# First model's experts: the extra chunk places are refilled for every group of four experts, not for the second group alone

## The chip, the cores and the metric

The program runs on one core of one Trainium2 chip. The metric is the device time of one execution in microseconds (us), as the median of several executions. Five engines work side by side and wait for each other through semaphores: TensorE (PE in the profile, with its weight loads as PEld), VectorE (DVE), ScalarE (ACT), GpSimd (POOL) and SyncE (SP), which here only issues transfers. The transfers themselves run on 16 DMA engines.

## The reference

Two small transformer-like models run one after the other on 256 tokens of width 1024, each with two layers; the output of the first goes into the second. The change concerns only the mixture of experts of the first model, which stands at the end of each of its two layers:

```
xt = xn.reshape(T, D)                       # 256 tokens x 1024
group_w, group_id = top_k(softmax(xt @ w_group), 1)       # 8 groups of 4 experts
top_logits, local_id = top_k(in_group_logits, 2)          # 2 of the 4 experts
gates = group_w * softmax(top_logits)
# for each of the 32 experts e, for the tokens that chose it:
h = silu(xb @ w_gate[e]) * (xb @ w_up[e])   # 1024 -> 256
y = h @ w_down[e]                           # 256 -> 1024
# weighted with the gates and summed into the token's row, then h = h + y
```

All numbers are float32. Each expert has 3 MB of weights, so one layer's experts are 96 MB that have to be read from memory once, whatever tokens choose. The second model has a mixture of its own, with experts twice as large; it runs through the same function by another branch.

## The kernel before

**Chunks and the ring.** Weights come in chunks of 128 partitions x 4096 float32 (2 MB each, one transfer a chunk). `ring` holds `RING = 6` of them. Every chunk is used in a fixed order, TensorE counts finished chunks up in the semaphore `w_used`, and the arrival of chunk n in its ring place is counted by `w_loaded(slot)`.

**Quads and items.** The function `moe` works on a quad of four experts at a time, so 32 experts are 8 quads (`NQ`). In the first model a quad needs `per_turn = 6` chunks, exactly the ring: chunks 0 to 3 hold the gate and up weights, chunks 4 and 5 the down weights. Tokens are gathered into windows of 32 for each expert. One pass over a quad with one window for each expert is an item. A quad whose fullest expert has more than 32 tokens needs a second item, which reuses the same six chunks; so a chunk's place comes free only in the last item of its quad. How many items each quad needs is computed on the chip (the tables in `offs`, which SP, POOL and PE load into registers).

An item is, on TensorE: four chunks of gate and up products (L2026), then adding the previous item's result into the output (`combine`, L1985), gathering the next item's tokens (L1977), turning the hidden values and gate weights (L2037, L2041), and two chunks of down products (L2051). ScalarE and VectorE move results between these steps. The last item gathers nothing.

**Who loads what.** SP issues all weight transfers, in program order, so that a wait of SP holds back everything behind it. For quads 1 to 7 SP waits, chunk by chunk, until the last item of the quad before has used the place, and then issues the chunk for it (`fetch`, L1916).

**The extra places.** Three more chunk places, `extra[spots[0..2]]`, lie in `arena`. They are filled before or at the start of the expert stage with chunks 0 to 2 of quad 1 (L838, L1921). GpSimd waits for all three and for the place in the ring, and then copies each from `extra` into `ring` (L2127); the copy counts `w_loaded` up by 16, as a transfer would. So for quad 1, and for it alone, SP fetches only chunks 3, 4 and 5.

**What follows.** Behind quad 7, SP issues the first six chunks of the next layer (`load_early`, L209) into the places as quad 7's chunks are used. After the first model's layer 0 comes `project1` of layer 1 (L498 on TensorE), after its layer 1 comes `final_norm1` and then `project2` of the second model (L1017).

Of the kernel before, what the change touches and what calls it, by code (L numbers as in the profile page):

```python
# [45 lines left out]
RING = 6  # L46
# [68 lines left out]
EXTRA1, EXTRA2 = 3, 4  # L115
# [4 lines left out]
def build(nc, dram, out):  # L120
    ctx = ExitStack()
    with ctx:
        def sb(name, shape, dt=F32):
            return ctx.enter_context(nc.sbuf_tensor(name, shape, dt))
# [3 lines left out]
        def sem(name):  # L128
            s = owners[-1].enter_context(nc.semaphore(name))
            layer_sems.append(s)  # L130
            return s
# [11 lines left out]
        ring = sb("ring", [P, RING, SLOT])  # L143
# [13 lines left out]
        offs = sb("offs", [P, 112], I32)  # L157
# [22 lines left out]
        def ar(at, *shape, n=P):  # L180
            size = int(np.prod(shape))
            v = arena[0:n, at:at + size]
            if len(shape) == 2:
                v = v.rearrange("p (a b) -> p a b", a=shape[0])
            if len(shape) == 3:
                v = v.rearrange("p (a b c) -> p a b c", a=shape[0], b=shape[1])
            return v
# [5 lines left out]
        def place(n):  # L193
            return (n + base[0]) % RING

        def w_loaded(s):
            return sets[turn[0]]["loaded"][s]

        def w_used():
            return sets[turn[0]]["used"]  # L200
# [7 lines left out]
        def load_early(sp, n, at, src, width=SLOT):  # L208
            sp.dma_start(ring[:, at, 0:width], src).then_inc(sets[1 - turn[0]]["loaded"][n], 16)  # L209
# [8 lines left out]
        def vectors_early(sp, model, l, i):  # L218
            vec_in = sets[i]["vec_in"]
            if model == 1:  # L220
                parts = ((vec[:, 0:N1], "vec1"), (row[:, 0:HEADS], "row1"), (small[:], "small1"))
            else:
                parts = ((vec[:, 0:N2], "vec2"), (row[:, 0:R2_N], "row2"), (small[:, 0:SMALL2], "small2"))
            for dest, name in parts:
                sp.dma_start(dest, dram[name][l]).then_inc(vec_in, 16)

        def first_chunks(model, l):
            if model == 1:
                return [(dram["w_rest1"][l], KT * REST)] + [(dram["w_in1"][l, n], SLOT) for n in range(3)] + [(dram["w_o1"][l, n], SLOT) for n in range(2)]
            return [(dram["w_in2"][l, n], SLOT) for n in range(RING)]  # L230
# [1611 lines left out]
        NQ = NE // QUAD  # L1842
        ROUNDS = T // WIN
        ITEMS = NQ + 2 * T // WIN
# [9 lines left out]
        extra = [ar(5632 + SLOT * i, SLOT) for i in range(4)]  # L1854
        RANK_AT, GATE_AT, LOADS_AT, QUAD_AT, LAST_AT = (i * (ITEMS + 1) for i in range(5))

        def moe(tag, feed, n0, f, extra_in, early, ng, gain, shift, gate_col, after):
# [4 lines left out]
            per_turn = 3 * QUAD * f // MW  # L1862
# [8 lines left out]
            extras = EXTRA1 if shared else EXTRA2  # L1871
            spots = (0, 1, 3) if shared else (0, 1, 2, 3)
            held = 0 if shared else EXTRA2
            kept = per_turn - held
            r0 = n0 - held
# [24 lines left out]
            def slot(n):  # L1900
                return (r0 + n) % RING

            def items(eng):
                return eng.value_load(meta[0:1, 0:1], min_val=NQ, max_val=ITEMS)
# [7 lines left out]
            with nc.Block() as block:  # L1912
                @block.sync
                def _(sp):
                    def fetch(q, n):
                        sp.dma_start(ring[:, place(r0 + n), :], feed(q, n)).then_inc(w_loaded(slot(n)), 16)  # L1916

                    for e in range(extras):
                        if e in early:
                            continue  # L1920
                        sp.dma_start(extra[spots[e]], feed(1, e) if shared else feed(0, kept + e)).then_inc(extra_in, 16)  # L1921
                    for n in range(RING, kept):
                        sp.wait_ge(w_used(), n0 + n - RING + 1)
                        sp.dma_start(ring[:, place(n0 + n), :], feed(0, n)).then_inc(w_loaded((n0 + n) % RING), 16)
                    sp.wait_ge(tables_ready, 1)
                    if after:
                        vectors_early(sp, *after, 1 - turn[0])

                    if per_turn == RING:
                        for q in range(1, NQ):  # L1930
                            last_item = sp.value_load(offs[0:1, LAST_AT + q - 1:LAST_AT + q], min_val=0, max_val=ITEMS * per_turn)
                            for n in range(EXTRA1 if q == 1 else 0, RING):
                                sp.wait_ge(w_used(), last_item + (n0 + n + 1))
                                fetch(q, n)
                        past_end = sp.value_load(offs[0:1, LAST_AT + NQ - 1:LAST_AT + NQ], min_val=0, max_val=ITEMS * per_turn) + per_turn
                    else:
                        n_items = items(sp)
                        q = sp.value_load(offs[0:1, QUAD_AT + 1:QUAD_AT + 2], min_val=0, max_val=NQ - 1)
                        for n in range(per_turn):
                            sp.wait_ge(w_used(), per_turn + (n0 + n - RING + 1) - (held if n < RING else 0))  # L1940
                            fetch(q, n)
                        with sp.Fori(2, n_items) as it:
                            q = sp.value_load(offs[0:1, bass.ds(QUAD_AT + it, 1)], min_val=0, max_val=NQ - 1)
                            for n in range(per_turn):
                                sp.wait_ge(w_used(), it * per_turn + (n0 + n - RING + 1))
                                fetch(q, n)
                        past_end = n_items * per_turn
                    if after:
                        ahead = first_chunks(*after)
                        for n in range(RING):  # L1950
                            sp.wait_ge(w_used(), past_end + (n0 + n - RING + 1))
                            load_early(sp, n, place(r0 + n), *ahead[n])
# [163 lines left out]
                @block.gpsimd  # L2116
                def _(pool):
                    nc.gpsimd.memset(gate_tab[:, NE * TT:(NQ + 1) * QUAD * TT], 0.0)
                    nc.gpsimd.memset(gwT, 0.0)
                    nc.gpsimd.memset(Yw, 0.0).then_inc(gwT_ready, 1)  # L2120
                    if shared:
                        pool.wait_ge(tables_ready, 1)
                        last_item = pool.value_load(offs[0:1, LAST_AT:LAST_AT + 1], min_val=0, max_val=ITEMS * per_turn)
                        for n in range(EXTRA1):
                            pool.wait_ge(extra_in, 16 * extras)
                            pool.wait_ge(w_used(), last_item + (n0 + n + 1))
                            nc.gpsimd.tensor_copy(ring[:, place(r0 + n), :], extra[spots[n]]).then_inc(w_loaded(slot(n)), 16)  # L2127

                @block.vector
                def _(dve):  # L2130
# [165 lines left out]
        for l in range(L):  # L2296
            with ExitStack() as stack:
# [5 lines left out]
                extra_in = sem("extra_in")  # L2303
# [5 lines left out]
        for l in range(L):  # L2309
            with ExitStack() as stack:  # L2310
# [5 lines left out]
                extra_in = sem("extra_in")  # L2316
# [83 lines left out]
```

## Time and profile before

| | |
|---|---|
| median of 3 executions | 2487.49 us (2485.6 to 2492.65) |
| profiled execution, its own time | 2486.36 us |
| span of the profiled execution | 2484.3 us |
| mean granted TensorE clock | 0.928 of full speed |
| PE busy | 2032.2 us (82%) |
| DVE busy | 631.6 us (25%) |
| ACT busy | 377.3 us (15%) |
| POOL busy | 76.6 us (3%) |
| transfers | 779.34 MB, mean 314 GB/s |

The span runs from the first to the last instruction of the core; the time contains a little more than the span (2.1 us). The first model's expert stage lies at 155 to 375 us (layer 0) and at 522 to 762 us (layer 1) of the span. The busy share of an engine is an average over all stages. What an expert stage waits for has to be read from that stretch alone.

### The profile page before, as it was taken

The page shows a single profiled execution, that of the slowest core. Times are in us where ns is not written, and L with a number is a line of the kernel's source. Part 1 is how long each engine was busy: PE and PEld are TensorE (multiplying, and loading weights), DVE is VectorE, ACT ScalarE, POOL GpSimd, SP SyncE. Part 2 cuts the span into 40 slices and gives each one's busy share as a digit, 9 for nine tenths or more (in the row PEclk, how much of TensorE's full clock was granted, in tenths as well). Part 3 has the DMA queues.
Part 4 walks back from the last instruction along what each step waited for, and adds up shares of the span by engine and source line. Part 5 has one row for each costly group of instructions (what it writes and reads, how often), then busy time and mean ns, then how long its engine had stood idle before and what let it go on. Part 6 is the DMA issues. An engine that isn't in the chain of part 4 may idle for free. (4 is left out here: it accounts for less than half of the span.)

```text
span 2484.3 us, 33657 instructions
## 1 busy us (share of the span) xinstructions
PE 2032.2 (82%) x14228; PEld 1287.2 (52%) x14229; DVE 631.6 (25%) x1483; ACT 377.3 (15%) x817; POOL 76.6 (3%) x104
## 2 busy tenths in 40 slices
PE   7997779998768999999866666689999998666665
PEld 6573336674334788888422222148888873222222
DVE  4551115631112345464200000022541121000001
ACT  2520002511002121101100000021211020000001
POOL 0210000210000001000000000000000000000000
PEclk9999989999998999999887888899999999888888
DMA  8569999449997331497999999963312379999997
GB/s 352 232 259 428 428 428 374 164 170 379 429 428 318 119 136 70 173 404 292 381 428 428 429 428 429 427 274 136 136 37 102 136 321 428 428 429 428 429 428 302
DMA packets 55841, 779.34 MB, mean 314 GB/s; under 512 B 6840, under 2 KB 7096, under 8 KB 8120
## 3 DMA queue, kind: packets, MB, share of 16 engines
q1 hardware_dynamic: 55736, 777.82, 75.3%
q8 instruction: 80, 1.31, 0.2%
q14 instruction: 25, 0.20, 0.0%
HBM read 776.75 MB, written 1.05 MB: 313 GB/s over the span
## 5 line engine op out<-in xcount | busy, mean ns | idle before, releaser
L2026 PE MATMUL bank<-ring,xnT 128*32 128x512 f32 x3136 | 484.6, 755 | 312.1 <-DMA ring<-in_w_exp 311.9
L2026 PEld LDWEIGHTS bank<-ring,xnT 128*32 128x32 f32 x3136 | 101.9, 125 | 680.5 <-DMA ring<-in_w_exp 358.2
L2051 PE MATMUL bank<-ring,arena 128*32 128x512 f32 x1440 | 172.2, 616 | 70.8 <-DMA ring<-in_w_exp 36.6
L1023 PE MATMUL bank<-xnT,ring 128*128 128x256 f32 x960 | 210.7, 379 | 0.0
L2223 DVE TENSOR_TENSOR arena<-bank,arena 128x256 f32<-128x256 f32 (+1 forms) x33 | 18.3, 553 | 726.6 <-PE bank L2026 523.9
L1023 PEld LDWEIGHTS bank<-xnT,ring 128*128 128x128 f32 x960 | 181.6, 190 | 28.4 <-issue 4.5
L1709 PE MATMUL bank<-xnT,ring 128*128 128x256 f32 x768 | 173.6, 379 | 0.0
L1709 PEld LDWEIGHTS bank<-xnT,ring 128*128 128x128 f32 x768 | 145.9, 190 | 21.5 <-issue 1.9
L1985 PEld LDWEIGHTS bank<-arena,xnT 128*128 128x128 f32 x592 | 112.5, 196 | 60.0 <-issue 40.7
L1985 PE MATMUL bank<-arena,xnT 128*128 128x256 f32 x592 | 141.7, 393 | 0.0
L2051 PEld LDWEIGHTS bank<-ring,arena 128*32 128x32 f32 x1440 | 48.5, 111 | 170.2 <-issue 72.5
L1977 PE MATMUL bank<-arena 128*128 128x128 f32 x1056 | 127.8, 281 | 0.4 <-DVE arena L2134 0.4
L1977 PEld LDWEIGHTS bank<-arena 128*128 128x128 f32 x1056 | 126.8, 197 | 2.5 <-DVE arena L2134 0.8
L251 DVE SCALAR_TENSOR_TENSOR arena<-arena 128x1024 f32<-128x1024 f32 x96 | 112.6, 1221 | 30.6 <-DMA arena<-in_w_ada 30.1
L2099 ACT ACTIVATE arena<-bank 128x256 f32<-128x256 f32 (+1 forms) x33 | 16.1, 487 | 510.1 <-PE bank L2026 510.1
L1017 PE MATMUL bank<-ring,xnT 128*128 128x512 f32 x192 | 85.9, 610 | 6.4 <-ACT xnT L375 6.4
L1716 PE MATMUL bank<-arena,ring 128*128 128x256 f32 x384 | 90.7, 379 | 0.0
L1716 PEld LDWEIGHTS bank<-arena,ring 128*128 128x128 f32 x384 | 73.0, 190 | 9.9
L2234 DVE COPY xnT<-bank 128x512 f32<-128x512 f32 x33 | 22.8, 691 | 217.2 <-PE bank L2051 217.2
L2080 ACT ACTIVATE xnT<-bank,mod,gains 128x128 f32<-128x128 f32 x64 | 24.1, 456 | 328.1 <-PE bank L1977 328.1
L1017 PEld LDWEIGHTS bank<-ring,xnT 128*128 128x128 f32 x192 | 37.6, 197 | 53.9 <-issue 51.8
L498 PE MATMUL bank<-ring,xnT 128*128 128x512 f32 (+1 forms) x128 | 56.9, 598 | 6.5 <-DMA ring<-in_w_rest 4.2
(439 smaller groups left out, 2009.0 us busy)
## 6 DMA issues: line engine op xcount, KB each, us to landing
ring<-in_w_exp SPq DMA_DIRECT2D x274, 2048.0 KB, 25.6
arena<-in_w_ada SPq DMA_DIRECT2D x24, 2048.0 KB, 11.7
ring<-in_w_in SPq DMA_DIRECT2D x20, 2048.0 KB, 25.9
ring<-in_w_merge SPq DMA_DIRECT2D x18, 2048.0 KB, 8.0
arena<-in_w_exp SPq DMA_DIRECT2D x14, 2048.0 KB, 15.8
ring<-in_w_o SPq DMA_DIRECT2D x8, 2048.0 KB, 11.7
ring<-in_w_conv SPq DMA_DIRECT2D x6, 2048.0 KB, 7.9
ring<-in_w_rest SPq DMA_DIRECT2D x2, 1696.0 KB, 19.3
```

Source lines behind the costliest of these rows:

```text
L251: last = nc.vector.scalar_tensor_tensor(w, w, 1.0, c, ALU.mult, ALU.mult, accum_out=mod_sums[:, l, 4 * ch + j:4 * ch + j + 1])
L498: last = nc.tensor.matmul(o[:, 0:width], xnT[:, k, P * t:P * t + P], w[:, k, :], start=k == 0, stop=k == KT - 1)
L1017: last = nc.tensor.matmul(o[:, 0:MW], xnT[:, k, P * (not first):P * (not first) + P], w[:, k, :], start=k == 0, stop=k == KT - 1)
L1023: last = nc.tensor.matmul(o[:, T * j:T * j + T], w[:, k, col:col + P], xnT[:, k, :], start=k == 0, stop=k == KT - 1)
L1709: last = nc.tensor.matmul(bank[m % 8][:, 0:T], w[:, k, P * (d % 4):P * (d % 4) + P], xnT[:, k, :], start=k == 0, stop=k == KT - 1)
L1716: last = nc.tensor.matmul(bank[m % 8][:, T:2 * T], w[:, k, P * d:P * d + P], ys[i][:, k, :], start=k == 0, stop=k == MT - 1)
L1977: last = nc.tensor.matmul(gather_banks[d // 4][:, P * (d % 4):P * (d % 4) + P], xtok[:, t, P * d:P * d + P], onehot[:, t, :], start=t == 0 ...
L1985: last = nc.tensor.matmul(bank[d // 2][:, T * (d % 2):T * (d % 2) + T], Yw[:, P * d:P * d + P], gwT, start=False, stop=ready is not None, ...
L2026: last = nc.tensor.matmul(o[rows(e), :], Xw[:, k, rows(e)], w[:, at:at + MW], start=k == 0, stop=k == KT - 1)
L2051: last = nc.tensor.matmul(o[rows(e), :], hidT[:, j, rows(e)], w[:, at:at + MW], start=j == 0, stop=j == ft - 1)
L2080: last = nc.scalar.activation(Xw[:, d, :], at_d, ACT.Identity, scale=gain[:, d:d + 1], bias=shift[:, d:d + 1])
L2234: nc.vector.tensor_copy(Yw[:, 0:MW], y0_bank[:, :]).then_inc(y0_taken, 1)
```

## The change

For q from 1 to 7, SP's order becomes: chunk 3 of quad q; then, as GpSimd's copies of quad q free the extra places, chunks 0 to 2 of quad q + 1 into the extra places (not for the last quad); then chunks 4 and 5 of quad q. GpSimd's copies now run for each of the seven quads, the first three chunks of each, when all three have arrived in `extra` and the ring's places are free. Nothing else changes: TensorE's, ScalarE's and VectorE's programs have the same rows with other line numbers. Every chunk is still transferred once; 18 more chunks a layer take the way through an extra place and are copied by GpSimd. The second model's experts take the other branches and keep their order.

```diff
@@ SyncE, in moe()
                     if per_turn == RING:
                         for q in range(1, NQ):
                             last_item = sp.value_load(offs[0:1, LAST_AT + q - 1:LAST_AT + q], min_val=0, max_val=ITEMS * per_turn)
-                            for n in range(EXTRA1 if q == 1 else 0, RING):
+                            sp.wait_ge(w_used(), last_item + (n0 + EXTRA1 + 1))
+                            fetch(q, EXTRA1)
+                            for n in range(EXTRA1 if q + 1 < NQ else 0):
+                                sp.wait_ge(w_loaded(slot(n)), 16 * ((r0 + n) // RING + 1) + 16 * q)
+                                sp.dma_start(extra[spots[n]], feed(q + 1, n)).then_inc(extra_in, 16)
+                            for n in range(EXTRA1 + 1, RING):
                                 sp.wait_ge(w_used(), last_item + (n0 + n + 1))
                                 fetch(q, n)
@@ GpSimd, in moe()
                         pool.wait_ge(tables_ready, 1)
-                        last_item = pool.value_load(offs[0:1, LAST_AT:LAST_AT + 1], min_val=0, max_val=ITEMS * per_turn)
-                        for n in range(EXTRA1):
-                            pool.wait_ge(extra_in, 16 * extras)
-                            pool.wait_ge(w_used(), last_item + (n0 + n + 1))
-                            nc.gpsimd.tensor_copy(ring[:, place(r0 + n), :], extra[spots[n]]).then_inc(w_loaded(slot(n)), 16)
+                        for q in range(1, NQ):
+                            last_item = pool.value_load(offs[0:1, LAST_AT + q - 1:LAST_AT + q], min_val=0, max_val=ITEMS * per_turn)
+                            pool.wait_ge(extra_in, 16 * extras * q)
+                            for n in range(EXTRA1):
+                                pool.wait_ge(w_used(), last_item + (n0 + n + 1))
+                                nc.gpsimd.tensor_copy(ring[:, place(r0 + n), :], extra[spots[n]]).then_inc(w_loaded(slot(n)), 16)
```

In SP's program, at the first two quads after quad 0 of layer 0, there stood before (`ring<-in_w_exp` is a chunk into its ring place, `REGISTER_ALU` belongs to the wait for `w_used` ahead of it, `TENSOR_LOAD offs` reads the quad's entry of the table):

```order
L1931 TENSOR_LOAD offs
L1931 ISA x2
L1933 REGISTER_ALU
L1916 DMA ring<-in_w_exp 128x4096
L1933 REGISTER_ALU
L1916 DMA ring<-in_w_exp 128x4096
L1933 REGISTER_ALU
L1916 DMA ring<-in_w_exp 128x4096
L1931 TENSOR_LOAD offs
L1931 ISA x2
L1933 REGISTER_ALU
L1916 DMA ring<-in_w_exp 128x4096
```

and stands now (`arena<-in_w_exp x3` are the three refills of the extra places):

```order
L1931 TENSOR_LOAD offs
L1931 ISA x2
L1932 REGISTER_ALU
L1916 DMA ring<-in_w_exp 128x4096
L1936 DMA arena<-in_w_exp 128x4096 x3
L1938 REGISTER_ALU
L1916 DMA ring<-in_w_exp 128x4096
L1938 REGISTER_ALU
L1916 DMA ring<-in_w_exp 128x4096
L1931 TENSOR_LOAD offs
L1931 ISA x2
L1932 REGISTER_ALU
```

The three refills, which belong to the next quad, have moved in between chunk 3 and chunks 4 and 5 of this quad, and for quads 2 to 7 the three transfers into ring places 0 to 2 are gone from the head of the group.

On GpSimd, a layer's expert stage ended before with three copies; now this piece stands seven times, once for each quad from 1 to 7:

```order
L2129 TENSOR_LOAD offs
L2129 ISA x2
L2132 REGISTER_ALU
L2133 COPY ring<-arena 128x4096
L2132 REGISTER_ALU
L2133 COPY ring<-arena 128x4096
L2132 REGISTER_ALU
L2133 COPY ring<-arena 128x4096
```

So 18 copies a layer are new, each between the arrival of a chunk in `extra` and its use by TensorE.

## Rows read from the trace of the kernel before

**Rows 1.** The page: what the DMA engines moved, in 40 slices of 62.1 us.

```profile
GB/s 352 232 259 428 428 428 374 164 170 379 429 428 318 119 136 70 173 404 292 381 428 428 429 428 429 427 274 136 136 37 102 136 321 428 428 429 428 429 428 302
```

**Rows 2.** Groups by line, 160 to 380 us and 525 to 765 us: busy, mean ns | idle before.

```profile
L2026 PE MATMUL bank<-ring,xnT 128*32 128x512 f32 x512 | 72.7, 702 | 40.3 <-DMA ring<-in_w_exp 40.2
...
L2026 PE MATMUL bank<-ring,xnT 128*32 128x512 f32 x576 | 79.0, 685 | 42.0 <-DMA ring<-in_w_exp 41.9
```

**Rows 3.** Windows over the steady part: busy of each engine, PEclk, DMA share, GB/s.

```profile
210.00:370.00 160.00, 115.45 (x787) 55.81 (x788) 16.90 (x45) 12.79 (x36) 0.00 (x0) 0.90 1.01 428
590.00:735.00 145.00, 105.39 (x748) 51.57 (x740) 16.65 (x45) 12.77 (x36) 0.00 (x0) 0.92 1.01 429
```

**Rows 4.** Windows of 2 us at the end of quad 0, layer 0 and layer 1.

```profile
180.00:182.00 2.00, 0.84 (x12) 0.36 (x13) 1.81 (x6) 0.37 (x1) 2.00 (x1) 1.00 0.73 299
182.00:184.00 2.00, 2.00 (x24) 0.72 (x20) 1.29 (x1) 0.00 (x0) 1.02 (x1) 1.00 0.04 16
184.00:186.00 2.00, 1.98 (x20) 0.45 (x16) 0.69 (x1) 0.59 (x1) 0.00 (x0) 1.00 0.77 172
564.00:566.00 2.00, 2.00 (x21) 2.00 (x19) 0.14 (x1) 1.14 (x4) 0.30 (x1) 1.00 0.65 279
566.00:568.00 2.00, 0.84 (x11) 0.36 (x13) 1.65 (x6) 0.37 (x1) 0.00 (x0) 1.00 0.00 0
568.00:570.00 2.00, 2.00 (x25) 0.64 (x18) 0.00 (x0) 0.00 (x0) 0.00 (x0) 1.00 0.00 0
570.00:572.00 2.00, 1.98 (x24) 0.49 (x20) 0.69 (x1) 0.59 (x1) 0.00 (x0) 1.00 0.83 197
```

**Rows 5.** SP's transfers by time: start, duration, count (as many as are merged).

```profile
172.85 10.96 SPq L1916 DMA_DIRECT2D ring<-in_w_exp  x2
...
558.66 11.06 SPq L1916 DMA_DIRECT2D ring<-in_w_exp  x2
```

**Rows 6.** PE by time, layer 0: start, duration [idle before].

```profile
185.16 7.07 PE L2026 MATMUL bank<-ring,xnT 128*32 128x512 f32 x64
192.17 3.72 PE L1985 MATMUL bank<-arena,xnT 128*128 128x256 f32 x16
...
201.06 3.64 PE L2051 MATMUL bank<-ring,arena 128*32 128x512 f32 x32 [1.16 <-ACT arena L2104]
...
245.75 1.92 PE L2026 MATMUL bank<-ring,xnT 128*32 128x512 f32 x16 [1.19 <-DMA ring<-in_w_exp]
...
363.25 3.09 PE L2026 MATMUL bank<-ring,xnT 128*32 128x512 f32 x16 [2.88 <-DMA ring<-in_w_exp]
366.27 4.20 PE L1985 MATMUL bank<-arena,xnT 128*128 128x256 f32 x16
...
371.42 3.64 PE L2051 MATMUL bank<-ring,arena 128*32 128x512 f32 x32 [0.52 <-DVE arena L2228]
...
384.51 1.75 PE L498 MATMUL bank<-ring,xnT 128*128 128x424 f32 x2 [2.34 <-DVE xnT L367]
```

**Rows 7.** PE by time, layer 1.

```profile
571.08 7.07 PE L2026 MATMUL bank<-ring,xnT 128*32 128x512 f32 x64
...
586.97 3.64 PE L2051 MATMUL bank<-ring,arena 128*32 128x512 f32 x32 [1.16 <-ACT arena L2104]
...
749.78 3.49 PE L2026 MATMUL bank<-ring,xnT 128*32 128x512 f32 x16 [2.27 <-DMA ring<-in_w_exp]
...
757.87 3.64 PE L2051 MATMUL bank<-ring,arena 128*32 128x512 f32 x32 [0.52 <-DVE arena L2228]
...
780.50 9.98 PE L1017 MATMUL bank<-ring,xnT 128*128 128x512 f32 x19 [2.87 <-ACT xnT L375]
```

**Rows 8.** One line, GpSimd's copies: ns min/median/max, first and last start.

```profile
L2127 POOL COPY ring<-arena x6: 3595/3598/3799, 172.1 to 560.7; 128x4096 f32<-128x4096 f32 x6
```

**Rows 9.** One window at the last chunk 3 of layer 0.

```profile
363.90:367.30 3.40, 3.40 (x15) 1.07 (x8) 0.39 (x1) 0.38 (x1) 0.00 (x0) 0.50 1.07 453
```

**Rows 10.** One line, VectorE's slot table, 165 to 380 us.

```profile
L2134 DVE TENSOR_TENSOR arena<-cst,arena x7: 424/425/3106, 172.9 to 320.3; 128x256 f32<-128x256 f32 x7
```

## The prediction

> **What bounds the kernel now.** I first looked where the change can act. The page's row of transfer rates [rows 1] has its 428 at slices 4 to 6 and again at 11 and 12: the first model's expert stages move weights at the highest rate that the row shows. The reader is to see there that a mere new order of the same transfers has little to win in those slices. The groups by line, cut to the two stages, give the size of TensorE's waits for chunks: 40.2 us in layer 0 and 41.9 us in layer 1 [rows 2], all at the gate and up products. The page's own total for that line is much larger, but most of it belongs to the second model, which the change does not touch. Could those 82 us be won? The windows over the steady part say no: the DMA share is 1.01 at 428 and 429 GB/s [rows 3] while TensorE is busy 72% of the time. TensorE waits because the transfers are full, not because a place is refilled late.
>
> So I looked for stretches in which the DMA engines stand idle although chunks are still to come. There is one in each layer, at the end of quad 0 [rows 4]. SP shows why: it issues chunk 3 of quad 1 at 172.85 us and its next transfer, chunk 4, ends 10.96 us later; in layer 1 it is 558.66 us and 11.06 us [rows 5]. In between, chunks 0 to 2 of quad 1 are already on the chip, TensorE is in the middle of quad 0's last item, and no place of the ring is free. The idle time is the missing share of the windows: 2 x (0.27 + 0.96 + 0.23) = 2.9 us in layer 0, and 2 x (0.35 + 1 + 1 + 0.17) = 5.0 us in layer 1 [rows 4].
>
> **The pace.** TensorE gets chunk 3 of quad 3 at 245.75 us and chunk 3 of quad 7 at 363.25 us, both after a wait for the transfer [rows 6]. That is 117.5 us for 24 chunks, 4.90 us a chunk, 29.4 us a quad. One item by itself takes 7.07 us of gate and up, reaches the down products 15.9 us after its start (201.06 - 185.16) and ends 3.64 us later: 19.5 us [rows 6]. So 9.8 us of each quad are waiting, before and after the change.
>
> **The change part by part.**
>
> The three early refills. GpSimd's first copy starts at 172.1 us and a copy takes 3.6 us [rows 8], so refills for quad 2 can be issued at about 175.7, 179.3 and 182.9 us in layer 0. The first two are queued before the idle stretch begins, and three transfers are 14.7 us of work, more than the stretch. In layer 1 the copies are done from about 557 us on, and the stretch is filled likewise. The whole transfer stream moves forward by 2.9 us and 5.0 us.
>
> The price in quad 1: its chunks 4 and 5 now come behind three others. In layer 0 they were asked for at 201.06 us [rows 6]. Transfers busy from 172.85 us to 181.5 us, then three refills and chunk 4, put chunk 4 at about 201 us and chunk 5 at 206 us, or 2 us more with the delay to the semaphore. That item ends some 3 to 5 us later than now. It costs nothing in the end, since all later items wait for the stream anyway. In layer 1 the request is at 586.97 us [rows 7]; the same count gives 586 and 591 us.
>
> The steady part. In each quad the stream is now chunk 3, three refills, chunk 4, chunk 5. TensorE has chunks 0 to 2 in the ring when an item starts and waits instead at the down products: about 6.7 us for chunk 4 and 3.1 us for chunk 5 (4.90 less one chunk's products, 1.82). The period stays 29.4 us as long as the queue never runs dry. When the third refill lands, chunks 4, 5 and the next quad's chunk 3 stand behind it, 14.7 us of work; the first copy ends 3.6 us later and the third 10.8 us later, so the new refills are in time by 11 and 4 us. Their 18 copies a layer run under TensorE's wait: from 9.8 us before chunk 5's arrival to 1.0 us after it, and the item ends 1.8 us after it. They are costed at nothing with that cover; without it, three copies would cost up to 10.8 us a quad.
>
> The end of the stage. Here part of the gain is lost again. Before, chunk 5 of quad 7 comes at 363.25 + 9.8 = 373.05 us, and the item ends at 371.42 + 3.64 = 375.06 us [rows 6], right behind it. Now quad 7's first three chunks are there early, and only three chunks follow quad 6's last: item 7 runs after chunk 5 of quad 6, and three transfers (14.7 us) are shorter than a last item. A last item takes 7.07 us, then 5.15 us (366.27 to 371.42), then 3.64 us, 15.86 us together [rows 6]. Layer 0: last transfer 373.05 - 2.9 = 370.15, quad 6's last 355.45, item 6 ends 357.3, item 7 at 373.1 us: 1.9 us earlier than 375.06. Layer 1: 749.78 + 9.8 - 5.0 = 754.6, less 14.7 is 739.9, plus 1.82 and 15.86 is 757.5 us, against 757.87 + 3.64 = 761.5 [rows 7]: 4.0 us earlier. Together 5.9 us.
>
> The clock. After a wait of 2.88 us the last chunk 3 took 3.09 us, not 1.92 as at 245.75 us [rows 6], with a granted clock of 0.50 over 3.4 us [rows 9], which is 1.2 GHz. Before the change that is hidden, because the last chunk was still on its way. Now item 7 starts right behind the two longest waits and nothing hides it. The trace of before does not show what such a pair of waits does. Below: no slow stretch, 0. Above: two like that of rows 9 in each layer, 2 x 1.7 us. I take one a layer, 1.7 us, since the waits before it are at least as long as those that preceded the slow stretches at 363.9 and 749.78 us.
>
> What follows each stage is not bound by transfers: `project1` of layer 1 begins when its normalised input is ready, and `project2` too [rows 6, 7]. So the gain at the end of the stage carries over, and the rest of the stream's lead does not help.
>
> **Sum.** 1.9 + 4.0 - 2 x 1.7 = 2.5 us. The profiled execution took 2486.36 us and would take 2483.9 us. The median shown is 1.1 us above it, so the forecast is 2485.0 us.
>
> **VectorE and the copies.** The line of VectorE's slot table has one execution of 3106 ns beside a median of 425 ns; it starts at 172.9 us, in GpSimd's first copy [rows 8, 10]. So an operation of VectorE that meets a copy can lose 2.7 us. The Trainium skill, page "SBUF — State Buffer", section "SBUF: two separate sides", says that VectorE and GpSimd share a pair of ports as an exclusive lock, taken by a VectorE operation with two inputs in SBUF against a GpSimd operation that reads SBUF, and that the loser waits for the whole instruction; this trace agrees, with the 3106 ns. This makes a rival (below). In the sum it costs nothing: the slot table is made just after an item begins, when the copies have ended 0.8 us before, and the gate weights just before the down products, which wait 6.7 us. By lost time alone, 2.7 us in each last item would make the sum 2.5 - 5.4, or 2.9 us slower.
>
> **The rivals.**
> - *Near nothing, as forecast* (0.70): a gain between 0 and 6 us.
> - *Copies in VectorE's way* (0.11): slow clocks shift items against copies until an operation of a last item is caught in each layer. Time 2490.4 us. For it: a margin of only 0.8 us. Against it: quad 7's copies are the last, and a single operation has 9 us until TensorE gathers. It still lies within 0.3%.
> - *The whole stretch is won* (0.13): no slow clock, and the next stages follow the transfers rather than TensorE. 2487.5 - 7.9 = 2479.6 us. For it: the idle time of rows 4. Against it: what follows waits for other engines [rows 6, 7].
> - *The queue runs dry* (0.06): SP holds chunks 4 and 5 behind refills, and these behind GpSimd. If a copy could only start at the end of an item, 11.6 us after the third refill landed, the next refill would be issued at 15.2 us against 14.7 us of queued work, and with some 2 us from issue to data each of 6 quads would lose 2.5 us, 30 us in both layers: 2517 us. It decides from a copy of about 8 us on, or a start more than 9 us late. Against it: 3.6 us a copy, at most 3.8, with the DMA engines full [rows 8].
>
> **How the numbers follow.** 0.3% of the time, 7.5 us, is about what a measurement of this kernel can tell from no change. Only the third case reaches it on the fast side (0.13), only the fourth on the slow side (0.06), which leaves 0.81 between. The range takes the bounds of the clock: none slow gives 2481.6, two a layer 2488.4; downwards it reaches on to the won stretch at 2479.6, upwards to the caught operations at 2490.4. So 2479.2 to 2490.5 us.
>
> **What would show it.** Right: no idle transfers at 182 to 184 and 566 to 570 us; TensorE's waits for chunks gone from the gate and up products to the down products (about 10 us in each of quads 1 to 6); 42 copies by GpSimd at 3.6 us; rates near 428 GB/s between; the last down products of layer 0 ending at 373 to 375 us, and the first of `project2` at 776 to 780 instead of 780.5 us. Wrong: a DMA share below 1 in the steady part, copies longer than 4 us, or last items far longer than 15.9 us plus one slow stretch.

## The result and the profile after

| | before | after |
|---|---|---|
| median of 6 executions each | 2489.39 us | 2472.44 us |
| ratio, 95% interval | | 0.9938 (0.9917 to 0.9958) |
| profiled execution, its own time | 2486.36 us | 2471.02 us |
| span | 2484.3 us | 2469.2 us |
| mean granted TensorE clock | 0.928 | 0.923 |
| layer 0's expert stage | 210.1 us | 206.9 us |
| layer 1's expert stage | 229.5 us | 224.1 us |

The changed kernel is faster by 17 us, 0.62%. The forecast was 2485.0 us, in a range of 2479.2 to 2490.5; the measured median is 12.6 us below the forecast and 6.8 us below the range. (The prediction started from the median of three executions before, 2487.5 us.) A stage's length in this table and below is the time from its first gate and up product to the end of its last down product; the rest is the span without both.

The groups by line over the two stages, 160 to 380 us and 525 to 765 us, answer [rows 2]. First the down products before, which [rows 2] do not have, layer 0 and layer 1, then both lines after:

```profile
L2051 PE MATMUL bank<-ring,arena 128*32 128x512 f32 x256 | 29.1, 594 | 8.6 <-ACT arena L2104 8.1 <-DVE arena L2228 0.5
...
L2051 PE MATMUL bank<-ring,arena 128*32 128x512 f32 x288 | 32.8, 594 | 9.8 <-ACT arena L2104 9.3 <-DVE arena L2228 0.5
```

```profile
L2031 PE MATMUL bank<-ring,xnT 128*32 128x512 f32 x512 | 56.7, 594 | 0.1
L2056 PE MATMUL bank<-ring,arena 128*32 128x512 f32 x256 | 43.4, 817 | 48.9 <-DMA ring<-in_w_exp 47.2 <-ACT arena L2109 1.2 <-DVE arena L2234 0.5
...
L2031 PE MATMUL bank<-ring,xnT 128*32 128x512 f32 x576 | 64.4, 599 | 0.1
L2056 PE MATMUL bank<-ring,arena 128*32 128x512 f32 x288 | 47.3, 796 | 47.6 <-DMA ring<-in_w_exp 43.6 <-ACT arena L2109 2.3 <-DVE arena L2234 1.7
```

The wait for chunks has left the gate and up products (40.2 and 41.9 us before, 0.1 now) and stands at the down products: 47.2 and 43.6 us. The short waits for ScalarE and VectorE that stood there before are now part of it. Over both lines TensorE's idle time is 48.9 us before and 49.0 after in layer 0, and 51.8 and 47.7 us in layer 1. The mean of one down product shows that the half clock went with the wait: 817 and 796 ns against 594 before.

The windows over the steady part and over the end of quad 0 answer [rows 3] and [rows 4] (columns as there):

```profile
210.00:370.00 160.00, 117.43 (x844) 57.40 (x848) 18.48 (x48) 13.75 (x38) 54.58 (x16) 0.85 1.01 431
590.00:735.00 145.00, 103.47 (x740) 51.26 (x736) 16.66 (x45) 12.11 (x35) 53.72 (x15) 0.84 1.01 431
...
182.00:184.00 2.00, 1.30 (x13) 0.51 (x17) 1.81 (x4) 0.00 (x0) 2.00 (x1) 1.00 0.94 393
184.00:186.00 2.00, 2.00 (x24) 0.62 (x16) 0.50 (x1) 0.46 (x1) 0.22 (x1) 1.00 1.04 438
...
564.00:566.00 2.00, 1.91 (x20) 0.81 (x24) 0.32 (x1) 0.00 (x0) 0.00 (x0) 1.00 0.94 401
566.00:568.00 2.00, 1.98 (x23) 0.48 (x16) 0.21 (x1) 0.58 (x1) 0.00 (x0) 1.00 1.02 434
```

The idle stretch after quad 0 is gone in both layers: the DMA share, 0.04 and 0.00 at its lowest before, is now 0.94 or more in each window. Two figures of the steady part are new: 431 GB/s where it was 428 and 429, and a granted clock of 0.85 and 0.84 where it was 0.90 and 0.92.

PE by time at the end of layer 0 and of layer 1 (start, duration [idle before]) answers [rows 6] and [rows 7]:

```profile
292.75 3.64 PE L2056 MATMUL bank<-ring,arena 128*32 128x512 f32 x16 [7.73 <-DMA ring<-in_w_exp]
...
351.16 3.64 PE L2056 MATMUL bank<-ring,arena 128*32 128x512 f32 x16 [7.72 <-DMA ring<-in_w_exp]
355.96 1.92 PE L2056 MATMUL bank<-ring,arena 128*32 128x512 f32 x16 [1.16 <-DMA ring<-in_w_exp]
357.92 7.07 PE L2031 MATMUL bank<-ring,xnT 128*32 128x512 f32 x64
...
369.61 3.64 PE L2056 MATMUL bank<-ring,arena 128*32 128x512 f32 x32 [0.53 <-DVE arena L2234]
...
728.94 3.64 PE L2056 MATMUL bank<-ring,arena 128*32 128x512 f32 x16 [7.71 <-DMA ring<-in_w_exp]
733.75 3.64 PE L2056 MATMUL bank<-ring,arena 128*32 128x512 f32 x16 [1.16 <-DMA ring<-in_w_exp]
737.16 7.36 PE L2031 MATMUL bank<-ring,xnT 128*32 128x512 f32 x64
...
749.12 3.64 PE L2056 MATMUL bank<-ring,arena 128*32 128x512 f32 x32 [0.52 <-DVE arena L2234]
```

The reader is to see the pace, the clock and the end. Chunk 4 of two quads that lie two apart comes at 292.75 and 351.16 us: 29.2 us a quad, 29.4 before. After the wait of 7.7 us chunk 4's 16 products take 3.64 us instead of 1.92, but the wait for chunk 5 behind them shrinks to 1.16 us. The window over the second of these stretches shows the granted clock, 0.50:

```profile
351.00:354.00 3.00, 2.84 (x16) 0.69 (x16) 0.00 (x0) 0.00 (x0) 3.00 (x2) 0.50 1.02 437
```

And the last item is bound by its own work: 15.3 us in layer 0 (357.92 to 373.25), 15.6 in layer 1.

### The profile page after: what moved, and what is told of

Same layout as the page of the kernel before. It is cut to its first block and busy times, and to the rows that moved or that the text cites. A ratio compares the mean times of both kernels' runs of the same rounds, so it can differ in the third digit from the quotient of the medians.

```text
span 2469.2 us, 33765 instructions
## 1 busy us (share of the span) xinstructions
PE 2018.6 (82%) x14228; PEld 1282.1 (52%) x14229; DVE 634.9 (26%) x1483; ACT 377.5 (15%) x817; POOL 205.5 (8%) x140
## 5 line engine op out<-in xcount | busy, mean ns | idle before, releaser
L2031 PE MATMUL bank<-ring,xnT 128*32 128x512 f32 x3136 | 446.8, 712 | 234.1 <-DMA ring<-in_w_exp 233.8
L2056 PE MATMUL bank<-ring,arena 128*32 128x512 f32 x1440 | 201.2, 696 | 148.1 <-DMA ring<-in_w_exp 126.7
L2133 POOL COPY ring<-arena 128x4096 f32<-128x4096 f32 x42 | 150.5, 3620 | 261.4 <-DMA arena<-in_w_exp 232.7
L251 DVE SCALAR_TENSOR_TENSOR arena<-arena 128x1024 f32<-128x1024 f32 x96 | 112.6, 1223 | 29.9 <-DMA arena<-in_w_ada 29.4
```

What stands on the lines that cost most here:

```text
L251: last = nc.vector.scalar_tensor_tensor(w, w, 1.0, c, ALU.mult, ALU.mult, accum_out=mod_sums[:, l, 4 * ch + j:4 * ch + j + 1])
L2031: last = nc.tensor.matmul(o[rows(e), :], Xw[:, k, rows(e)], w[:, at:at + MW], start=k == 0, stop=k == KT - 1)
L2056: last = nc.tensor.matmul(o[rows(e), :], hidT[:, j, rows(e)], w[:, at:at + MW], start=j == 0, stop=j == ft - 1)
```

## The experiments

Each ratio is to the kernel before on the same chip, with its 95% interval.

**The same kernels again.** `before_again` and `after_again` change nothing. `layer0_only` and `layer1_only` use the new order in one layer (SyncE's part; GpSimd makes its copies for quads 1 to `LAST`):

```diff
+            LAST = NQ - 1 if after == (1, 1) else 1     # layer 1 only: after == (2, 0)
...
+                            if q > LAST:                # the old order, no copies
+                                for n in range(RING):
+                                    sp.wait_ge(w_used(), last_item + (n0 + n + 1))
+                                    fetch(q, n)
+                                continue
...
-                            for n in range(EXTRA1 if q + 1 < NQ else 0):
+                            for n in range(EXTRA1 if q < LAST else 0):
```

> The kernel before, once more, to see how far two of its traces and medians differ. Two theories on the 15.1 us between the profiled spans. Stream: only what happens inside the two expert stages belongs to the change (3.3 and 5.4 us, 8.7 us together); the other 6.4 us outside them are half-clock stretches of TensorE that fall elsewhere in every execution. Clock: the change makes the granted clock fall better outside the stages each time. Stream expects this second trace of the unchanged kernel to have stage lengths within 1 us of the first (210.1 and 229.5 us), but stretches outside them that differ from the first trace by several us either way. Clock expects the parts outside the stages to repeat within 1 us. Ratio to the kernel before: 1.000, within 0.2%, by both.

> The changed kernel, once more. Both theories expect stage lengths within 1 us of the first trace of it (206.9 and 224.1 us). Stream expects the gain outside the stages to be a different number in this trace, between -5 and +7 us, and the ratio to come nearer to 8.7 us, 0.9965, than the first measurement's 0.9938. Clock expects 6 us again outside the stages and a ratio of 0.993 to 0.994.

> The change in layer 0 of the first model alone; layer 1 keeps the old order. Stream expects 3.3 us from the layer 0 stage and nothing else of its own: ratio about 0.9987 (0.997 to 1.000 with the noise of the clock). Clock expects half of the whole gain or more, 8 us, ratio 0.9968, since the lumped waits of one layer should bring their share outside of the stage. Both expect a layer 1 stage of 229.5 us, as before the change.

> The change in layer 1 of the first model alone. Stream expects 5.4 us from the layer 1 stage, ratio about 0.9978. Clock expects 9 us or more, ratio 0.9964 or less. Both expect a layer 0 stage of 210.1 us, as before the change, and idle transfers for 5 us after quad 0 gone in layer 1 and 2.9 us still there in layer 0.

**Where the gain is: the stretch or the steady part.** `quad2_only` sets `LAST = 2`: one round of three refills in each layer, for quad 2. `from_quad3` loads quad 2 in the old order and refills for quads 3 to 7, five rounds. The change itself has six rounds a layer.

> The extra places are refilled once only, for quad 2; from quad 3 on the old order (all six chunks by SP into the ring, no copies). Stream theory: the whole gain is the idle stretch after quad 0, and quads 3 to 7 add nothing. So the stages are 210.1 - 2.9 = 207.2 us and 229.3 - 5.9 = 223.4 us, as short as with the full change (206.9 and 223.1), and the ratio is about 0.9965. Rival, steady part: the gain comes from moving TensorE's waits to the down products in every quad, or from the refills' faster transfers (4.84 instead of 4.89 us each); then this kernel keeps a third of it at most, stages of 209 and 227.5 us, ratio 0.999.

> The counterpart: quad 2 is loaded in the old order, and the extra places are refilled for quads 3 to 7 only. Stream theory: the idle stretch after quad 0 stays, 15 refills save 0.05 us each, and the last item now ends 1.2 us behind the transfers: stages of 210.5 and 229.8 us, ratio 1.0000 to 1.0005. Rival, steady part: most of the gain stays, stages of 208 and 225 us, ratio 0.9975.

**The cover over the copies.** `copies_twice` makes every copy twice:

```diff
- nc.gpsimd.tensor_copy(ring[:, place(r0 + n), :], extra[spots[n]]).then_inc(w_loaded(slot(n)), 16)
+ nc.gpsimd.tensor_copy(ring[:, place(r0 + n), :], extra[spots[n]]).then_inc(w_loaded(slot(n)), 8)
+ pool.wait_ge(w_loaded(slot(n)), 16 * ((r0 + n) // RING + 1) + 16 * q - 8)
+ nc.gpsimd.tensor_copy(ring[:, place(r0 + n), :], extra[spots[n]]).then_inc(w_loaded(slot(n)), 8)
```

> The change with every copy by GpSimd made twice, 7.2 us a chunk instead of 3.6. The prediction's cover: in quads 1 to 6 chunk 2 comes late in the gate and up products, but the wait for chunk 4 hides it (by a hair, 34.1 against 34.3 us), and the queue does not run dry. Not hidden are the first refills after quad 0 (transfers idle for about 3.5 us in layer 0 and 1.7 us in layer 1) and chunk 2 of the last item, 6.5 us late in each layer. Stages 206.9 + 10.0 = 216.9 us and 223.1 + 8.2 = 231.3 us, ratio about 1.0035. Rival, no cover: every quad pays for its copies, about 5 us in each of quads 2 to 7, and the stages are 240 to 260 us.

**More places.** `four_places` has `EXTRA1 = 4`, with the refills ahead of chunk 4, for quad 2 only. Its fourth place overwrites the conditioning row `c_all`, from which layer 1 of the first model still works out the second model's modulation. So the second model computes with other values, its experts get other tokens and more items, and only the two stages of the first model can be compared.

> A version that should beat the change: four extra places instead of three (the fourth lies where the stage's small tables were, which move to another tile), refilled once, for quad 2; from quad 3 on the old order, so that the last item is bound by its transfer again. Stream theory: one more chunk is on its way early. Layer 1: refills start with the first copy (1.4 us before chunk 3 could be asked for) and the idle stretch is shorter by another chunk, 5.9 + 4.9 + 1.4 = 12 us: stage 217 to 218 us. Layer 0: the copies now wait for a fourth chunk, which lands 4.9 us later, so 3.3 us of idle transfers appear before the first refill; net 1.9 us of the 2.9: stage 208.2 us. Ratio about 0.9945. Rival: the lead is lost at the change to the old order, since items 1 and 2 end later and the ring is refilled late; then the stages are 209 and 224 us or more.

**A version built on these.** `ladder` gives each quad its own number of chunks that go through an extra place. The fourth place is used in layer 1 alone, where `c_all` is no longer needed (SyncE's part):

```diff
+            four = after == (2, 0)
+            via = [0, 4 if four else 3, 3, 3, 3, 3, 3, 0, 0]
...
+                            for n in range(via[q], QUAD):
+                                sp.wait_ge(w_used(), last_item + (n0 + n + 1))
+                                fetch(q, n)
+                            for n in range(via[q + 1]):
+                                sp.wait_ge(w_loaded(slot(n)), 16 * ((r0 + n) // RING + 1) + 16 * q)
+                                sp.dma_start(extra[spots[n]], feed(q + 1, n)).then_inc(extra_in, 16)
+                            for n in range(QUAD, RING):
+                                sp.wait_ge(w_used(), last_item + (n0 + n + 1))
+                                fetch(q, n)
```

> A version built on what the runs showed. In both layers quads 2 to 6 take their first three chunks through the extra places and quad 7 takes the old order, so that the last item is bound by its transfer again; in layer 1, where the space is no longer needed by then, quad 1 has four extra places, so that one more chunk comes early and the first refill starts behind the first copy. Stream theory: layer 0 saves the 0.6 us by which the last item ended later behind its last chunk than before, 206.4 us; layer 1 saves 1.4 + 4.9 us at its start and 1.6 us at its end, 215.5 us against 223.1. Ratio to the kernel before 0.993. Rival, lost again: the ring-only quad at the end lets transfers stand idle or the lead is lost in quad 2 as with four_places; then the stages are 207 to 208 and 220 us or more, no better than the change.

> The changed kernel a third time, beside ladder on the same chip. Stream theory: stages of 206.9 and 223.1 us within 1 us, something between -5 and +7 us outside them, ratio 0.9965 within 0.002.

**Chance or program.** Two repeats, and a pause behind the stages:

```diff
+        with nc.Block() as block:
+            @block.vector
+            def _(dve):
+                for i in range(2):
+                    nc.vector.memset(ar(5632 + 2048 * i, 2048), 0.0)
         final_norm1()
```

> Ladder once more. Its stages are 8.4 us shorter than those of the changed kernel, yet both medians were 2470 us. Theory noise: half-clock stretches outside the stages fall by chance in each execution, and medians of six runs can differ by 5 us; then this repeat comes out 8 us below the changed kernel of the same call, give or take 5. Theory program: each program has its own typical loss outside the stages, fixed by when its parts start; then it is again within 3 us of the changed kernel.

> The changed kernel beside it. Noise: ratio 0.9962 within 0.002 (9.4 us). Program: ratio 0.9945 again, between 0.9935 and 0.9955, as the mean of the three measurements so far.

> The changed kernel with a pause of some 3 to 5 us between the first model's last expert stage and its final normalisation: VectorE clears two unused pieces of memory in a block of its own, with the barrier that ends every block. Nothing else moves. Noise: slower than the changed kernel by the length of the pause, 3 to 5 us. Program: what follows falls elsewhere, so the difference is anything from 0 to 10 us and repeats in the median; above all the stretches behind the stages differ in granted clock.

> The kernel before with the same pause. Noise: ratio 1.0012 to 1.002. Program: anything from 0.998 to 1.004; if the kernel before has an unlucky place, a pause can cost nothing at all.

**What was measured.** "Medians" is the kernel's median less that of the kernel before, in us.

| kernel | ratio (interval) | medians | layer 0 | layer 1 | rest of span |
|---|---|---|---|---|---|
| before | | | 210.1 | 229.5 | 2044.6 |
| before_again | 0.9991 (0.9975 to 1.0007) | -0.2 | 209.7 | 229.3 | 2047.4 |
| after | 0.9938 (0.9917 to 0.9958) | -17.0 | 206.9 | 224.1 | 2038.2 |
| after_again | 0.9966 (0.9949 to 0.9983) | -7.3 | 207.0 | 222.7 | 2051.9 |
| after_third | 0.9936 (0.9919 to 0.9953) | -17.2 | 207.4 | 224.0 | 2040.2 |
| after_fourth | 0.9966 (0.9948 to 0.9984) | -7.7 | 208.6 | 224.3 | 2043.7 |
| layer0_only | 0.998 (0.9963 to 0.9997) | -5.7 | 206.7 | 229.1 | 2050.9 |
| layer1_only | 0.9972 (0.9954 to 0.999) | -6.0 | 210.3 | 222.5 | 2048.6 |
| quad2_only | 0.9965 (0.9946 to 0.9983) | -9.4 | 207.4 | 224.0 | 2036.9 |
| from_quad3 | 1.0003 (0.9989 to 1.0016) | -0.8 | 211.7 | 228.5 | 2044.9 |
| copies_twice | 1.009 (1.0068 to 1.0112) | +24.6 | 225.9 | 242.5 | 2047.6 |
| four_places | not comparable | | 210.6 | 219.5 | |
| ladder | 0.9936 (0.9918 to 0.9954) | -17.3 | 206.6 | 216.4 | 2043.3 |
| ladder_again | 0.9954 (0.9935 to 0.9972) | -10.8 | 206.9 | 217.1 | 2051.4 |
| after_pause | 0.998 (0.9962 to 0.9999) | -6.3 | 206.9 | 224.6 | 2046.4 |
| before_pause | 1.0039 (1.002 to 1.0058) | +8.8 | 210.2 | 229.4 | 2048.8 |

*The stages repeat, the rest does not.* A layer with the old order lies within 0.6 us in four traces (209.7 to 210.3, 229.1 to 229.5), one with the new within 1.9 and 2.0 us in six traces (206.7 to 208.6, 222.5 to 224.6). By the means of these traces (of `after_pause` too) the new order saves 2.8 us in layer 0 and 5.6 us in layer 1, and each layer alone brings its own share. In `layer1_only` the windows at 180 to 186 us, in layer 0, have DMA shares of 0.75, 0.04 and 0.82 as before, and those at 564 to 568 us, in layer 1, 0.97 and 1.02. The rest of the span moves by 14 us between two traces of the same changed kernel, and its half-clock stretches move with it. Outside the two stages the granted clock stood at half for 277 us in `after` (rest 2038.2) and for 343 us in `after_again` (rest 2051.9). Over the fifteen comparable traces of the table the two go together (correlation 0.84). The windows over 770 to 1165 us, behind the stages, show the same on a small scale for two traces of the unchanged program, first `before`, then `before_again`, whose rest is 2.8 us longer:

```profile
770.00:1165.00 395.00, 379.40 (x3030) 314.15 (x3031) 179.75 (x336) 70.86 (x119) 8.10 (x7) 0.99 0.51 203
```

```profile
770.00:1165.00 395.00, 380.56 (x3014) 314.62 (x3015) 177.62 (x332) 69.75 (x119) 8.10 (x7) 0.97 0.50 198
```

So the 6.4 us that the first pair of traces shows outside the stages cannot be put down to the change: repeats of one kernel differ by twice as much. The theory *clock*, which expected this gain each time, fails on `after_again`, which came out at 0.9966 with a rest longer than that of `before`. *Stream* holds for the stages of the repeats within 2 us (it had said 1), but its ratio for `after_third`, 0.9965 within 0.002, was missed (0.9936), so it does not explain the whole of each measurement.

*The stretch is the gain.* `quad2_only`, with three refills a layer, has the whole of it (207.4 and 224.0 us); `from_quad3`, with fifteen, has next to none (211.7 and 228.5). The steady part adds nothing that counts. In `from_quad3` layer 0 came out 1.2 us above what was expected and layer 1 1.3 us below. Its trace shows the half clock behind it: in layer 0 quad 6's chunk 5 took 3.64 us and the last item's gate and up products 7.56 us, in layer 1 1.92 and 7.07 us.

*The cover is thinner than I had it.* In `copies_twice` the stages are 225.9 and 242.5 us, 9.0 and 11.2 us above what was expected: every quad pays, though less than the rival's 5 us. GpSimd by time:

```profile
202.80 3.60 POOL L2133 COPY ring<-arena 128x4096 f32<-128x4096 f32 x1 [8.33 <-DMA arena<-in_w_exp]
...
221.47 3.60 POOL L2135 COPY ring<-arena 128x4096 f32<-128x4096 f32 x1
233.17 3.60 POOL L2133 COPY ring<-arena 128x4096 f32<-128x4096 f32 x1 [8.10 <-DMA arena<-in_w_exp]
```

Six copies take 22.3 us; then comes the third refill, which can only be issued when its place is copied, and the next copies wait 8.1 us until it has landed. That loop is 30.4 us, longer than the 29.2 of six transfers. Over the six quads that makes some 7 us, most of the 9.0 in layer 0. The rate in the steady part of layer 0 agrees, 414 GB/s against 431. I had only asked whether the queue would run dry, and missed the loop through the third place. An estimate from these numbers: the loop binds from (29.2 - 8.1) / 3 = 7.0 us a copy; with 3.6 us it takes 19 us and is harmless.

*A fourth place helps in layer 1 only.* In layer 0 the copies wait for a fourth chunk, and in quad 2 the lead is lost again: TensorE had used quad 1's chunk 4 so late (a wait of 7.75 us and then 3.64 us at half clock) that quad 2's chunk 4 was asked for when the queue was all but empty. SP issued it at 213.70 us, the transfer before it landed at 214.74 and this one at 221.87 us, 7.1 us later where 4.9 is the pace. The windows of `four_places` over that time show the DMA engines idle for some 2 us (shares of 0.59 and 0.75):

```profile
212.00:215.00 3.00, 1.86 (x12) 0.20 (x8) 0.00 (x0) 0.00 (x0) 3.00 (x2) 0.50 0.59 164
215.00:218.00 3.00, 3.00 (x16) 0.54 (x12) 0.00 (x0) 0.59 (x1) 3.00 (x2) 0.50 0.75 306
```

`ladder` fetches chunk 3 of quad 2 in between and reaches 216.4 us in layer 1, and 217.1 in `ladder_again`. In the first of these traces the last item waits for its last chunk, as meant:

```profile
739.65 1.92 PE L2059 MATMUL bank<-ring,arena 128*32 128x512 f32 x16 [0.52 <-DVE arena L2237]
742.91 1.92 PE L2059 MATMUL bank<-ring,arena 128*32 128x512 f32 x16 [1.34 <-DMA ring<-in_w_exp]
```

In `ladder_again` half-clock stretches (3.64 us each for chunks 2 and 3 of quad 7) made the item late enough that the chunk was there.

*The medians are blunter than their number suggests.* `ladder` has stages 8 us shorter than the change, yet its median was 0.1 us below the change's on one chip and 3.1 us below on another. The pause is 4.7 us long in `before_pause` (18.99 to 23.69 us between the last down product and `project2`); the medians rose by 8.8 us there and by 1.4 us in `after_pause`, beside `after_fourth`. This does not tell chance from program. *Noise* has `after_fourth` right (0.9966) and both pauses wrong (1.4 us and 1.0039, forecast 3 to 5 us and at most 1.002); *program* has both pauses right and `after_fourth` wrong (0.9935 to 0.9955); `ladder_again` lies on the border of both. The four measurements of the change give -17, -7, -17 and -8 us. By the scatter of their executions each is good to some 4 us (95%), so 17 and 7 lie further apart than that scatter readily explains. The last three were made on three different chips; a difference between chips was not tested.

## Why the prediction was wrong

**What bounds the stages: right.** The transfers do, in the steady part as before; filling the idle stretch is the gain inside them, as `quad2_only` and `from_quad3` show.

**The idle stretch: right in layer 0, too small in layer 1.** The landings of the transfers in the two traces say how far the stream has moved. Counted from the stage's first product, the last expert chunk landed at 208.1 us before and 204.2 after in layer 0, and at 227.5 and 220.5 us in layer 1. Of these 3.9 and 7.1 us the faster pace makes 0.9 in each layer, which leaves 3.0 and 6.2 us. The forecast was 2.9 and 5.0. In layer 1 the forecast had left out two windows ahead of those in [rows 4], in which the DMA engines were not full either, 0.7 us together:

```profile
560.00:562.00 2.00, 2.00 (x11) 1.77 (x10) 0.00 (x0) 0.00 (x0) 2.00 (x2) 1.00 0.69 262
562.00:564.00 2.00, 2.00 (x20) 1.97 (x19) 0.00 (x0) 0.00 (x0) 2.00 (x1) 1.00 0.94 393
```

The last item starts behind quad 6's chunk 5, not behind the last transfer, and there layer 1 had gained a little more. One transfer took 5.8 us instead of 4.9 before the change and lay ahead of quad 7's chunk 3; after it, one of 5.6 us lay behind that chunk. So the last item could start 2.0 us earlier than the prediction's 5.0 and the pace allow.

**The pace: missed.** 29.4 us a quad became 29.2, 0.9 us a layer: a refill landed 4.85 us after the transfer before it (median), a chunk into the ring 4.89 us. I had said that the period stays.

**The waits in the quads: right.** From quad 2 on TensorE waits up to 7.7 us for chunk 4. That contains the 1.16 us in which it waits for ScalarE or VectorE anyway, so 6.6 us are the transfer's; the forecast was 6.7. It waits 1.2 us for chunk 5 where 3.1 was forecast; the half clock in between makes 1.7 of the difference. In quad 1 of layer 0 chunks 4 and 5 came 38.7 and 43.5 us after the stage's first product; the forecast's 201 and 206 us, or 2 us more, are 36 to 38 and 41 to 43 us after it.

**The clock at the end of the stage: the term that was mis-sized.** I took one half-clock stretch, 1.7 us, in each layer's last item. Item 7 of layer 0 runs at full clock from its first product (7.07 us). The half clock falls earlier, in chunk 4's products, where the wait for chunk 5 hides it. In layer 1 it reached chunk 5 (3.64 us, 1.7 lost) and a little of item 7 (7.36 us, 0.3 lost); in `layer1_only` and `after_again` that stage is 1.5 us shorter. So the term is 0 and 2.0 us in the first pair of traces, not 1.7 and 1.7. Over the twelve last items in the new order, six for each layer, it was about 0 seven times and about 2 us five times, 0.8 us on average.

**The last item: nearly right.** It takes 15.3 us where I had 15.86, since the step behind the gate and up products that I had read, 4.20 us at 366.27 us [rows 6], was itself at half clock. That is 0.5 us a layer.

**The sum.** Forecast 0.2 us in layer 0 and 2.3 in layer 1 (each with its 1.7 for the clock). Measured 3.3 and 5.4. Layer 0: 0.2 + 1.7 clock + 0.9 pace + 0.5 last item = 3.3. Layer 1: 2.3 - 0.3 clock + 0.9 pace + 0.5 last item + 2.0 for the stream = 5.4.

**The size of the total: the step that failed most.** The prediction made 2.5 us, and its main case a gain of 0 to 6; the stages gave 8.7 in the first pair of traces and 8.5 on average over all. The other 8 us of the measured 17 come from outside. The prediction treated the single trace and its 1.1 us distance from the median as exact, and took everything behind the stages to carry over unchanged. In fact that part took 2044.6 and 2047.4 us in two traces of the kernel before and 2038.2 to 2051.9 us in four of the changed one, and it was longer where more of it ran at half clock. Over single executions of one kernel a lower mean clock goes with a longer time, but loosely (correlation -0.5 over 230 executions), so the clock is not shown to be all of it. Taken over 36 executions of the change and 85 of the kernel before, in four measurements, the means are 2476.0 and 2486.4 us: 10.4 us, of which the stages explain 8.5. Whether the remaining 2 us belong to the change stays open, and so does the reason why two measurements gave 17 and two 7 to 8.

**The signs.** The idle stretch, the waits, the 42 copies of 3.6 us, the rates and the end of layer 0 (373.25 us) came as the prediction had them. The first product of `project2` came at 770.07 us, not at 776 to 780: 10.4 of the 15.1 us between the two spans were won by then, 8.7 of them in the stages.

**The rivals.** *Whole stretch won* gave 7.9 us with the next stages following the transfers. The size came close to the stages' 8.7, but by luck: what follows still waits for other engines, VectorE ahead of `project1` and ScalarE ahead of `project2`. *Queue runs dry* did not happen (431 GB/s), and its own bound of 8 us a copy was near the 7.0 of the loop, which is another mechanism. *Copies in VectorE's way* did not happen at the end. Two lines of VectorE, the slot table and then the gate weights, 165 to 765 us (ns min/median/max), and GpSimd's copies:

```profile
L2140 DVE TENSOR_TENSOR arena<-cst,arena x16: 424/426/2843, 174.4 to 707.9; 128x256 f32<-128x256 f32 x16
```

```profile
L2144 DVE TENSOR_TENSOR arena<-arena x16: 415/425/2065, 182.8 to 722.2; 128x256 f32<-128x256 f32 x16
```

```profile
L2133 POOL COPY ring<-arena x42: 3595/3600/3889, 173.3 to 731.2; 128x4096 f32<-128x4096 f32 x42
```

Among 42 copies the worst execution is no longer than before (2843 ns against 3106). The long ones belong to quads 0 and 1. The one of 2843 ns held TensorE up for 0.2 us in quad 0, where TensorE does not wait for chunks; nothing waited for the other. The Trainium skill, page "SBUF — State Buffer", section "SBUF: two separate sides", holds that the loser of the shared ports waits for the other's whole instruction; the 2843 and 2065 ns beside medians of 425 agree.

## What to carry to other kernels

A loop that is bound by transfers gains nothing from a deeper or better ordered queue in its steady part; look for the places where the DMA engines really stand idle, measure them, and fill those. One round of three refills at the start did here what six rounds did. When a place is filled, copied and refilled, ask for the period of that loop (copies plus one transfer to its landing), not only whether the queue runs dry. And compare the length of the changed stage over several traces before you believe a difference of medians of 0.5%.

## What the runs showed of the hardware

Transfers of the same 2 MB ran faster into the extra places than into the ring. In `after` the 36 refills landed 4.83 to 4.92 us after the transfer before them, 4.85 in the median; between full transfers into the ring it is 4.89. The same chunks took 4.89 us into the ring before the change, so the source does not make the difference. Which property of the destination does this was not tried.

A long wait costs TensorE little if a second wait follows. After 7.7 us of idleness chunk 4's products ran at a granted clock of 0.50, 1.2 GHz (3.64 us instead of 1.92), and the wait for the next chunk shrank by that much. The mean granted clock in the steady part fell from 0.90 to 0.85 while the time of a quad went from 29.4 to 29.2 us. Where no wait followed, at the end of a stage, the half clock cost about 2 us in five of twelve cases.

The part of this program outside the two stages took 2038.2 to 2051.9 us in four traces of one and the same kernel.
